# Placing products of the experts as split fp32r products inside the next expert, and all weights stored as tiles of 8 KB rows

### Which function is being tuned?

```python
def swiglu(h, w_gate, w_up, w_down):
    return (jax.nn.silu(h @ w_gate) * (h @ w_up)) @ w_down

def moe_swiglu(h, w_router, w_gate, w_up, w_down):
    B, S, Dm = h.shape
    t = h.reshape(B * S, Dm)                       # 256 x 1024
    probs = jax.nn.softmax((t @ w_router).astype(jnp.float32), axis=-1)
    top_p, top_i = lax.top_k(probs, TOP_K)         # 2 of 8
    top_p = top_p / jnp.sum(top_p, axis=-1, keepdims=True)
    combine = jnp.sum(jax.nn.one_hot(top_i, N_EXPERTS, dtype=jnp.float32) * top_p[..., None], axis=1).astype(h.dtype)
    out = jnp.zeros_like(t)
    for e in range(N_EXPERTS):                     # gate, up: 1024 x 3584; down: 3584 x 1024
        out = out + combine[:, e:e + 1] * swiglu(t, w_gate[e], w_up[e], w_down[e])
    return out.reshape(B, S, Dm)
```

### What was edited?

The placing products are no longer made at the end of an expert but after the first load of the next one, and once more behind the loop. In the first trip they place zeros, which GpSimd writes ahead. The output of an expert is split in two fp32r parts (`ysplit`), and each of the four placing products becomes two fp32r products. The token weight is gathered by a product with one column (`place_weight`) and goes into the activation; the placing matrix is then the transposed 0/1 matrix. `scatterT` and `ysplit` lie in the memory of `hT`. All weights are stored in memory so that a load is 128 rows of 8 KB. The products of an expert take 128 stationary columns before and after.

```diff
-                load(first + j, w_in[:, :, bass.ds(p * 256 + c * D, 256)], **loop)
+                load(first + j, w_in, p + c * GROUPS, **loop)
...
-                sp.dma_start(raw_of(n).rearrange("p (k n) -> p k n", k=k), src).then_inc(slot_filled[RAW_OF[n]], 16)
+                sp.dma_start(raw_of(n), w[bass.ds(tile * P, P), :]).then_inc(slot_filled[RAW_OF[n]], 16)
...
# TensorE, gather()
+                    if k == 3:
+                        for tt in range(TT):
+                            last = mm(bank(5)[0:CAP, 4 * CAP:4 * CAP + 1], gatherP[:, tt, :], place_weight[:, tt:tt + 1],
+                                      start=(tt == 0), stop=(tt == TT - 1))
...
+            def scatter(before):
+                pe.wait_ge(sT_ready, before + 1)
+                pe.wait_ge(y_split, before * 2 + 2)
+                for d in range(2):
+                    for tt in range(TT):
+                        for w in range(2):
+                            last = mm(bank(4 + 2 * tt + d), scatterT[0:CAP, tt * P:(tt + 1) * P],
+                                      ysplit[0:CAP, w, d * 512:(d + 1) * 512], start=(w == 0), stop=(w == 1))
+                        last.then_inc(scattered, 1)
...
-                    if j == 2:
+                    if j == 0:
+                        scatter(i)
+                    if j == 3:
                         for tt in range(TT):
-                            last = nc.tensor.transpose(bank(7)[0:CAP, tt * P:(tt + 1) * P], scatterP[:, tt, :], ident)
+                            pe.wait_ge(added[tt], i * 2 + 2)
+                        for tt in range(TT):
+                            last = nc.tensor.transpose(bank(7)[0:CAP, tt * P:(tt + 1) * P], gatherP[:, tt, :], ident)
                         last.then_inc(sT_transposed, 1)
...
-                pe.wait_ge(sT_ready, i + 1)
-                pe.wait_ge(xe_ready, i * 2 + 4)
-                for d in range(2):
-                    for tt in range(TT):
-                        if tt == 0:
-                            pe.wait_ge((yt_act, yt_dve)[d], i + 1)
-                        mm(bank(4 + 2 * tt + d), scatterT[0:CAP, tt * P:(tt + 1) * P],
-                           ytok[0:CAP, d * 512:(d + 1) * 512], start=True, stop=True).then_inc(scattered, 1)
+            pe.wait_ge(xe_ready, items * 2 + 2)
+            scatter(items)
...
# ScalarE, end of an expert
-                act.wait_ge(y_half, i + 1)
-                nc.scalar.copy(ytok[0:CAP, 0:512], bank(2)[0:CAP, :]).then_inc(yt_act, 1)
+                for d in range(2):
+                    if d == 0:
+                        act.wait_ge(y_half, i + 1)
+                    else:
+                        used(MOE + PER_ITEM - 1, i, PER_ITEM)
+                    nc.scalar.copy(ysplit[0:CAP, 0, d * 512:(d + 1) * 512], bank(2 + d)[0:CAP, :]).then_inc(y_hi, 1)
                 hi(MOE + PER_ITEM + 2, i, PER_ITEM)
...
# VectorE
-                        v.tensor_tensor(act_e[0:CAP, :], silu_e[0:CAP, :], bank(1)[0:CAP, :], ALU.mult).then_inc(act_done, 1)
+                        if c == 0:
+                            dve.wait_ge(weight_ready, i + 1)
+                        v.scalar_tensor_tensor(out=act_e[0:CAP, :], in0=silu_e[0:CAP, :], scalar=slot_weight[0:CAP, :],
+                                               in1=bank(1)[0:CAP, :], op0=ALU.mult, op1=ALU.mult).then_inc(act_done, 1)
...
                     lo(MOE + j + 2, i, PER_ITEM)
+                    if j == 1:
+                        add_scattered(i)
...
-                used(MOE + PER_ITEM - 1, i, PER_ITEM)
-                v.tensor_copy(ytok[0:CAP, 512:1024], bank(3)[0:CAP, :]).then_inc(yt_dve, 1)
-                for j in range(4):
-                    half, tt = j // 2, j % 2
-                    dve.wait_ge(scattered, i * 4 + (j + 1))
-                    piece = h[:, tt, half * 512:(half + 1) * 512]
-                    v.tensor_tensor(piece, piece, bank(4 + 2 * tt + half), ALU.add).then_inc(added[tt], 1)
+                for d in range(2):
+                    dve.wait_ge(y_hi, i * 2 + (d + 1))
+                    v.tensor_tensor(ysplit[0:CAP, 1, d * 512:(d + 1) * 512], bank(2 + d)[0:CAP, :],
+                                    ysplit[0:CAP, 0, d * 512:(d + 1) * 512].bitcast(F32), ALU.subtract).then_inc(y_split, 1)
                 lo(MOE + PER_ITEM + 2, i, PER_ITEM)
+            add_scattered(items)
...
# GpSimd, and the host's layout
+            pool.wait_ge(h_ready[3], 2 * TT)
+            nc.gpsimd.memset(ysplit.bitcast(F32), 0.0).then_inc(y_split, 2)
+            nc.gpsimd.memset(scatterT.bitcast(F32), 0.0).then_inc(sT_ready, 1)
...
+    for name in _COLUMNS:
+        arrays[name] = tiles(np.asarray(inputs[name]).reshape(KT, P, -1, 256), 2, 1, 0, 3)
+    for name in _ROWS:
+        arrays[name] = tiles(np.asarray(inputs[name]).reshape(-1, 2, P, D), 0, 2, 1, 3)
+    for name in _EXPERTS:
+        arrays[name] = tiles(np.asarray(inputs[name]).reshape(NEXP, 2, 4, P, CHUNKS, 512), 0, 4, 1, 3, 2, 5)
```

More of the change, by code:

```diff
@@ L317, in trunk_kernel @@
         gatherP = take(TT, CAP)
-        scatterP = take(TT, CAP)
-        scatterT = take(S)
+        place_weight = take(TT)
+        slot_weight = take(1)
         silu_e = take(512)
         act_e = take(512)
-        ytok = take(D)
         take = carve(frarena)
@@ L325, in trunk_kernel @@
         actT = take(2, 4, P)
+        take = carve(hT[:, :, :, :].rearrange("p a b c -> p (a b c)"))
+        scatterT = take(S)
+        ysplit = take(2, D)
         slot_filled = [sem(f"slot_filled{s}") for s in range(RAWS + MORE_RAWS)]
@@ L375, in trunk_kernel @@
             "silu_done", "act_done", "act_turned", "actT_hi", "actT_ready"))
-        y_half, yt_act, yt_dve = sem("y_half"), sem("yt_act"), sem("yt_dve")
+        y_half, y_hi, y_split, weight_ready = sem("y_half"), sem("y_hi"), sem("y_split"), sem("weight_ready")
         scattered, added = sem("scattered"), [sem(f"added{tt}") for tt in range(TT)]
         normed = sem("normed")
[L381 to L391, removed]
+        w_in, w_kv, w_q = t["hgrn_w_in"], t["w_kv"], t["dil_w_q"]
+        hg_out, at_out = t["hgrn_w_out"], t["dil_w_out"]
+        ff_g, ff_u, ff_d = t["ffn_w_gate"], t["ffn_w_up"], t["ffn_w_down"]
+        moe_g, moe_u, moe_d = t["moe_w_gate"], t["moe_w_up"], t["moe_w_down"]
         consts, params, gains = t["consts"], t["params"], t["gains"]
@@ L404, in _, with load @@
         def _(sp):
-            def load(n, src, t=0, per=0):
+            def load(n, w, tile, t=0, per=0):
                 back = distance(RAW_OF, n, per)
@@ L409, in load @@
                     sp.wait_ge(split_ready, t * per + (n - back + 1))
-                k = src.shape[1]
-                sp.dma_start(raw_of(n).rearrange("p (k n) -> p k n", k=k), src).then_inc(slot_filled[RAW_OF[n]], 16)
+                sp.dma_start(raw_of(n), w[bass.ds(tile * P, P), :]).then_inc(slot_filled[RAW_OF[n]], 16)
             def load_hg(p, first, order=(1, 0, 2, 3), **loop):
@@ L416, in load_hg @@
                     c = (1, 0, 2, 3)[j]
-                    load(first + j, w_in[:, :, bass.ds(p * 256 + c * D, 256)], **loop)
+                    load(first + j, w_in, p + c * GROUPS, **loop)
             def load_out(first, w):
                 for j in range(4):
-                    load(first + j, w[:, 2 * j:2 * j + 2, :])
+                    load(first + j, w, j)
             def load_ff(kind, i, n, **loop):
                 if kind == "down":
-                    load(n, ff_d[:, bass.ds(i * 2, 2), :], **loop)
+                    load(n, ff_d, i, **loop)
                 else:
-                    load(n, (ff_g if kind == "gate" else ff_u)[:, :, bass.ds(i * 256, 256)], **loop)
+                    load(n, ff_g if kind == "gate" else ff_u, i, **loop)
             def load_att(g, first, **loop):
                 for j in range(3 * NBR):
-                    w, c = ((w_kv, 0), (w_q, 0), (w_kv, NBR * D))[j // NBR]
-                    load(first + j, w[:, :, bass.ds(g * 256 + (c + j % NBR * D), 256)], **loop)
+                    w, c = ((w_kv, 0), (w_q, 0), (w_kv, NBR * GROUPS))[j // NBR]
+                    load(first + j, w, g + (c + j % NBR * GROUPS), **loop)
             def load_moe(e, js, first, **loop):
@@ L438, in load_moe @@
                     kind, c, half = MOE_LOADS[j]
[L439 to L443, removed]
+                    w = {"gate": moe_g, "up": moe_u, "down": moe_d}[kind]
+                    load(first + j, w, e * (2 * CHUNKS) + (2 * c + half), **loop)
             def load_gain(g, row):
@@ L1056, in _ @@
                         tokens_hi(i + 1)
-                act.wait_ge(y_half, i + 1)
-                nc.scalar.copy(ytok[0:CAP, 0:512], bank(2)[0:CAP, :]).then_inc(yt_act, 1)
+                for d in range(2):
[4 more added lines that the diff above has]
+                    nc.scalar.copy(ysplit[0:CAP, 0, d * 512:(d + 1) * 512], bank(2 + d)[0:CAP, :]).then_inc(y_hi, 1)
                 hi(MOE + PER_ITEM + 2, i, PER_ITEM)
```

(27 more changed lines are left out.)

### Where does the old version spend its time?

One profiled execution on the slowest core, in us unless ns is written; L12 is line 12 of the kernel. 1 busy time (PEld: TensorE's weight loads), 2 busy tenths in 40 slices (PEclk: granted clock), 3 DMA queues, 4 the chain that ended last, 5 costly groups with the idle time before them and its releaser, 6 DMA issues.

```text
span 1754.9 us, 25254 instructions
## 1 busy us (share of the span) xinstructions
PE 1680.3 (96%) x9586; PEld 1441.7 (82%) x9586; DVE 1347.7 (77%) x1210; ACT 1004.1 (57%) x810; POOL 82.2 (5%) x29
## 2 busy tenths in 40 slices
PE   6997999989999999799999999999999999999997
PEld 6986999978888987688788788788788788787886
DVE  5775555577768595588888888888888888888887
ACT  4563433433333433377677677677677677676776
POOL 0000000013213040000000000000000000000000
PEclk9998999999999999799999999999999999999999
DMA  8452555645334252599999999999999999999993
GB/s 276 137 187 73 187 196 192 203 129 184 112 104 137 78 188 74 195 342 372 328 348 377 330 346 372 328 354 371 329 349 374 327 347 374 327 353 358 344 350 143
DMA packets 234356, 460.34 MB, mean 262 GB/s; under 512 B 7120, under 2 KB 83152, under 8 KB 234192
## 3 DMA queue, kind: packets, MB, share of 16 engines
q1 hardware_dynamic: 234320, 459.85, 73.9%
HBM read 458.77 MB, written 1.05 MB: 262 GB/s over the span
## 4 chain that ended last, share of the span: by engine, by line
PE 59%; issue 34%; POOL 4%; DVE 1%; ACT 1%; DVEq 0%; POOLq 0%; ACTq 0%
PE ps L530 18%; PE ps L532 18%; PE ps L531 18%; POOL arena L1466 4%; PE ps L783 2%; PE ps L797 1%; PE ps L844 1%; ACT split L872 1%; PE ps L706 0%; PE ps L766 0%; PE ps L732 0%; DVE arena L1442 0%; PE ps L720 0%; DVE split L1084 0%; DVE arena L1262 0%
## 5 line engine op out<-in xcount | busy, mean ns | idle before, releaser
L1084 DVE TENSOR_TENSOR split<-raw,split 128x2048 fp32r<-128x2048 f32 x376 | 868.7, 2314 | 215.5 <-ACT split L872 211.4
L872 ACT CAST split<-raw 128x2048 fp32r<-128x2048 f32 x376 | 718.3, 1911 | 370.2 <-PE ps L532 368.8
L530 PE MATMUL ps<-split,frarena 128*128 128x512 f32 (+1 forms) x1624 | 624.3, 384 | 5.1 <-DVE arena L1262 3.8
L532 PE MATMUL ps<-split,frarena 128*128 128x512 f32 (+1 forms) x1624 | 615.9, 379 | 0.0
L531 PE MATMUL ps<-split,frarena 128*128 128x512 f32 (+1 forms) x1624 | 612.8, 377 | 0.0
L530 PEld LDWEIGHTS ps<-split,frarena 128*128 128x128 f32 x1624 | 305.2, 188 | 64.1 <-issue 8.5
L532 PEld LDWEIGHTS ps<-split,frarena 128*128 128x128 f32 x1624 | 305.1, 188 | 59.4
L531 PEld LDWEIGHTS ps<-split,frarena 128*128 128x128 f32 x1624 | 305.2, 188 | 58.9 <-issue 1.7
L530 PE MATMUL ps<-hT,split 128*128 128x256 f32 x672 | 189.8, 282 | 15.2 <-DVE arena L1262 8.4
L531 PE MATMUL ps<-hT,split 128*128 128x256 f32 x672 | 187.5, 279 | 0.0
L532 PE MATMUL ps<-hT,split 128*128 128x256 f32 x672 | 187.3, 279 | 0.0
(11 more groups left out here) (186 smaller groups left out, 1396.3 us busy)
## 6 DMA issues: line engine op xcount, KB each, us to landing
raw<-in_moe_w_gate SPq DMA_DIRECT2D x98, 1024.0 KB, 5.1
raw<-in_moe_w_up SPq DMA_DIRECT2D x97, 1024.0 KB, 5.5
raw<-in_moe_w_down SPq DMA_DIRECT2D x88, 1024.0 KB, 5.1
raw<-in_w_kv SPq DMA_DIRECT2D x24, 1024.0 KB, 7.5
raw<-in_hgrn_w_in SPq DMA_DIRECT2D x16, 1024.0 KB, 6.7
cst<-in_moe_w_up SPq DMA_DIRECT2D x16, 1024.0 KB, 6.1
cst<-in_moe_w_down SPq DMA_DIRECT2D x16, 1024.0 KB, 5.0
raw<-in_dil_w_q SPq DMA_DIRECT2D x12, 1024.0 KB, 6.4
```

The costliest lines, as they stand in the source:

```text
L530: mm(out, stationary(0), moving(0), start=start, stop=False, **more)
L532: return mm(out, stationary(1), moving(0), start=False, stop=stop, **more)
L872: nc.scalar.copy(split[:, SPLIT_OF[n], 0, :], raw_of(n)).then_inc(hi_ready, 1)
L1084: v.tensor_tensor(split[:, s, 1, :], raw_of(n), split[:, s, 0, :].bitcast(F32), ALU.subtract).then_inc(split_ready, 1)
```

### What were the times without the change?

| | before |
|---|---|
| time, median of 3 | 1756.96 us |
| profiled execution: its own time | 1756.73 us |
| profiled execution: span | 1754.9 us |
| PE busy | 1680.3 us (96%) |
| PE weight load busy | 1441.7 us (82%) |
| DVE busy | 1347.7 us (77%) |
| ACT busy | 1004.1 us (57%) |
| DMA: moved, mean rate, share of 16 engines | 460.34 MB, 262 GB/s, 73.9% |
| DMA packets under 2 KB / under 8 KB / all | 83152 / 234192 / 234356 |
| 760 to 1240 us: PE busy, DMA share, rate | 478.4 of 480 us, 0.96 to 0.98, 349 to 358 GB/s |
| 0 to 40 us: PE busy, DMA share, rate | 25.01 of 40 us, 0.85, 281 GB/s |

### What did the forecast say?

The prediction took TensorE to bound the expert layer, waiting for no load there. Boundaries 11.1 plus start 1.4, less gathered weight 4.3 and end 2.4, saved 5.8 us: 1751 us, range 1744 to 1758.

### What happened to the run time?

The edit hardly moved the run time (-0.34%).

| | before | after |
|---|---|---|
| time, median | 1756.31 us (1754.2 to 1760.42, 8 runs) | 1750.95 us (1747.37 to 1754.61, 8 runs) |
| ratio | | 0.9966, 95% interval 0.9951 to 0.9981 |
| profiled execution: its own time | 1756.73 us | 1752.99 us |
| profiled execution: span | 1754.9 us | 1751.2 us |

The change takes 0.34% off, 5.4 us by the medians; by the interval 0.19% to 0.49%. The two profiled executions differ by 3.7 us in span. First the head of the page after: the engines' busy times, and the DMA packets.

The account below looks back on a forecast made before the run.

Parts of the forecast that it names:

- The main cause: Expert layer: the placing products stand on TensorE's path and cost 4.17 us an expert, 0.40 of it a wait.
- The boundaries save 11.1 us: Between experts: seven boundaries cost 29.2 us before, eight placings with seven waits about 18.1 after.
- The open wait: Before the fp32r placing products: TensorE waits some 0.5 us for two subtractions, past the next expert's first load.
- The gathered token weight costs 4.3 us: At each of nine gathers: four short passes added, 0.12 us each, 4.3 us lost.
- The end costs 2.4 us: Kernel end: last adds stand behind two subtractions and one `lo` of 2.29 us; about 2.4 us more.
- The start saves 1.4 us, as the first weights land sooner: Kernel start: the one clear place where a load is waited for, so 8 KB rows save 1.4 us.
- The additions fit between the first loads of an expert: Start of an expert: additions delay the next `lo`, but the three buffers just cover it; no cost in the sum.
- The rival, a `lo` of 2.3 us per expert: An expert's first loads: crowded VectorE hands over split weights late, TensorE waits, 1769 us; slower was given 0.13.
- the 5.8 us: Whole kernel: the saving forecast as the sum of its terms, 11.1 + 1.4 - 4.3 - 2.4.

### Why the prediction held, and which of its terms did not

The prediction was 1751 us, and the kernel took 1750.95 us; that the two agree so closely is in part luck, as the terms below show. The main cause is the one it named: the placing products stand on TensorE's path, and their cost per expert fell from 4.17 to 2.21 us. From one expert's gather to the next 126.05 us became 124.31 us, seven times. The cause was tested by parts. With the placing change alone the kernel took 1752.68 us against 1756.92 us (ratio 0.9968 to 0.9992); with the 8 KB rows alone it took 1756.65 us (0.9992 to 1.0014). Whether the rows add something beside the placing change is not settled: both together have the ratio 0.9951 to 0.9981.

Both halves of the placing change are needed: the cheaper product and the later place. With fp32 products inside the next expert the kernel took 1762.5 us, since an fp32 product of 512 columns costs 0.86 us and two fp32r ones 0.46 us. That kernel still gathered the token weight apart, some 3.3 us that fp32 products would not need; without it, by estimate, some 1759 us would be left, still above 1756.92 us, but this was not run. With fp32r products at the end of their own expert it took 1783.68 us, since TensorE then waits 3 us for the split of the output and, in six of seven trips, runs on at half its clock for some microseconds. Here split products pay because the split is hidden behind the next expert's first load.

Term by term:

- *The boundaries save 11.1 us* (seven placings of 4.17 us before, eight of 1.83 us with seven waits of 0.5 us after). Held: seven of 2.21 us and one of zeros at 1.86 us leave 11.9 us. The open wait was 0.29 us, not 0.5; the prediction's own rows give 0.3 (VectorE's `lo` ends at 861.47, two subtractions of 0.68 us follow, and the first load is through at 862.5).
- *The gathered token weight costs 4.3 us* (four short passes, nine gathers, 0.12 us each). Right in kind, too high: a gather in the loop took 3.86 us to the next product instead of 3.52, so 0.34 us; with 0.56 us for the first one some 3.3 us.
- *The end costs 2.4 us.* Held: from the last gather to the end 24.02 us instead of 21.91, of which 0.34 is the longer gather, so 1.8 us. TensorE waits 2.86 us for the last split, and the last additions stand behind a `lo` that nobody needs.
- *The start saves 1.4 us, as the first weights land sooner.* This step failed. It took the wait on the weights as if it stood alone. With larger rows the four first weight loads took 2.82 us to issue instead of 8.26, and ScalarE's wait for the first of them fell from 1.40 to 0.68 us. But the rounding then started 2.5 us behind the second token tile's first use, in all four traces with these rows, and in the changed kernel that tile and the gain were used 0.9 us later (9.23 and 8.05 us instead of 8.36 and 7.17). The first product started at 18.47 us instead of 18.32. In three other kernels with these rows it started at 17.41 us (the rows alone, and fp32 products inside the next expert, both with the tile used at 8.18 us) and at 18.38 us (fp32r products at the end of their own expert, tile at 9.15 us); with the placing change and the old rows at 18.59 us. So the term lay between a loss of 0.2 us and a gain of 1.2 us. Why the tile came late in two of the four traces is open. At the first gather nothing of it is left to be seen: the trace that started last, at 18.59 us, reached it at 730.38 us, the changed kernel at 731.12 us.
- *The additions fit between the first loads of an expert.* Held: no wait of TensorE for split weights in seven experts. The rival, a `lo` of 2.3 us per expert on the path and 1769 us, did not come.
- *Not foreseen: the clock at the first expert.* In the profiled execution the granted clock stayed at 0.50 until 745 us, before until about 735 us. From the first gather to the first expert's product 9.01 us passed instead of 7.15 (0.56 of the difference is the gathered weight), and from there to the next gather 2.3 us more than the placing of zeros explains. Without this the profiled pair would show more than its 3.7 us.

So the sum was hit partly because errors met: in the profiled execution the boundaries and the gather came out 1.8 us better, the end 0.6 us better, the start 1.6 us worse, and the clock, which had no term, took some 3.6 us. That would leave 3.0 of the 5.8 us; the profiled pair shows 3.7, as the seven trips were some 0.8 us shorter in all than the placing and the gather explain. The after times spread from 1747.37 to 1754.61 us, more than any of the small terms. Whether the late clock belongs to the change was not tested. The first product came 9.0 us behind the first gather in all four traces with the weight gather and 7.1 us in both without it; the clock was back 8 to 14 us behind the gather's start in the four, and some 4 us in the two (in one of them, the 8 KB rows alone, it dipped once more, from 743 to 746 us).

The Trainium skill (TensorE: Matmul & The Clock Gate, section "What's actually happening") has the engine at 1.2 GHz when idle and at 2.4 GHz when busy. The trace with fp32r at the end of the expert agrees in part: behind a wait of 3.0 us the granted clock fell to 0.50, with TensorE busy again at 872 us it was 1.00, but during the wait itself (866 to 868 us) it was 1.00, and behind one of seven such waits it did not fall. The Trainium skill (FP8 and Floating Point Precision, section "TensorE Precision Notes") gives true fp32 four passes through the array. The trace agrees roughly, with 0.86 us for an fp32 product and 0.23 us for an fp32r one, 3.7 times.

### What carries over to other kernels?

Price a short piece of work on the busiest engine by the distance between the steady products on its two sides, not by the lengths of its instructions: that read 4.17 us where the eight records showed a wait of only 0.40. A cheaper form that needs preparation by other engines can cost more than it saves unless it comes with a place where that preparation is hidden, as the 1783.68 us here show; test the two halves apart before keeping one. A transfer that lands earlier saves only up to the next thing that its user waits for, here the second token tile, so count the arrival that comes last.

### What did the runs show that was not expected?

- A wait of TensorE of 3.0 us at the end of an expert cost more than itself: with fp32r products at the end of their own expert, the granted clock fell to 0.50 for a few microseconds behind it in six of seven trips, so that in one of them eight products took 3.1 us (867.88 to 870.94) instead of 1.9. It is not a fixed price: behind the remaining one, and behind the wait of 2.86 us at the end of the changed kernel, the clock stayed at 1.00 through the placing. The kernel before also stood at this place, but 0.40 us, and its clock stayed at 1.00.
- Rows of 8 KB cut the DMA engines' busy share in the expert layer from about 0.97 to 0.92 to 0.93 at nearly the same rate (354 to 361 GB/s), and the median landing of a gate load from 5.1 to 4.8 us, and moved no product in the steady experts. With the placing change and the old rows that landing took 5.8 us, and the steady experts took 124.33 us against 124.31: an almost fully busy DMA was not what the kernel waited for.
